# Loading the first four modulation pieces by rows instead of by columns

**Profile.** One profiled execution on the slowest core, in us unless ns is written; L12 is line 12 of the kernel. 1 busy time (PEld: TensorE's weight loads), 2 busy tenths in 40 slices (PEclk: granted clock), 3 DMA queues, 4 the chain that ended last, 5 costly groups with the idle time before them and its releaser, 6 DMA issues. The chain is left out here.

```text
span 2746.3 us, 39870 instructions
## 1 busy us (share of the span) xinstructions
PE 2482.5 (90%) x16940; PEld 1530.3 (56%) x16940; DVE 902.2 (33%) x1540; ACT 517.9 (19%) x964; POOL 95.5 (3%) x64
## 2 busy tenths in 40 slices
PE   6999999889989988999479999998898999799993
PEld 3546654554577555555345466546545775555552
DVE  2246412431558222111212553124406582311102
ACT  2133302310133021101020332022102230210100
POOL 0000000100022000000000000001000210000000
PEclk8999999999979989999789999998999899799996
DMA  7221053103411251999452211321143012539992
GB/s 244 99 103 62 1 184 107 47 31 126 154 42 47 92 220 69 407 419 414 163 195 87 93 61 62 138 92 46 62 150 126 20 57 83 215 137 411 417 388 100
DMA packets 144997, 409.94 MB, mean 149 GB/s; under 512 B 9447, under 2 KB 37095, under 8 KB 136105
## 3 DMA queue, kind: packets, MB, share of 16 engines
q1 hardware_dynamic: 128744, 388.37, 37.4%
q10 hardware_dynamic: 14336, 12.59, 1.4%
q0 software_dynamic: 1728, 6.29, 0.7%
HBM read 388.59 MB, written 18.64 MB: 148 GB/s over the span
## 5 line engine op out<-in xcount | busy, mean ns | idle before, releaser
L296 PE MATMUL ps<-hT,ring 128*128 128x384 f32 x1344 | 460.8, 503 | 25.7 <-ACT hT L417 12.1
L296 PEld LDWEIGHTS ps<-hT,ring 128*128 128x128 f32 x1344 | 262.1, 197 | 211.2 <-issue 38.8
L296 PE MATMUL ps<-ring,hT 128*128 128x512 f32 x768 | 336.8, 599 | 3.9 <-PEq L1197 3.9
L296 PE MATMUL ps<-arena,ring 128*128 128x384 f32 x768 | 251.3, 489 | 12.1 <-DVE arena L479 8.1
L296 PEld LDWEIGHTS ps<-ring,hT 128*128 128x128 f32 x768 | 147.2, 192 | 192.6 <-issue 191.5
L296 PEld LDWEIGHTS ps<-arena,ring 128*128 128x128 f32 x768 | 146.0, 191 | 115.5 <-issue 16.6
L1666 PE MATMUL ps<-ring,arena 128*32 128x256 f32 x3072 | 169.1, 380 | 4.6 <-DVE arena L1878 4.6
L328 PE MATMUL ps<-cst,arena 128*128 128x128 f32 x492 | 88.2, 336 | 92.6 <-DVE arena L1918 33.5
L1666 PE MATMUL ps<-arena 128*32 128x256 f32 x3072 | 169.1, 380 | 0.0
L328 PEld LDWEIGHTS ps<-cst,arena 128*128 128x128 f32 x492 | 71.4, 174 | 122.2 <-DVE arena L1918 36.0
L1666 PEld LDWEIGHTS ps<-ring,arena 128*32 128x32 f32 x3072 | 97.9, 110 | 71.7 <-DVE arena L1878 5.8
(11 more groups left out here) (267 smaller groups left out, 2641.2 us busy)
## 6 DMA issues: line engine op xcount, KB each, us to landing
ring<-in_e_w SPq DMA_DIRECT2D x48, 2048.0 KB, 14.4
arena<-in_e_w SPq DMA_DIRECT2D x48, 2048.0 KB, 15.4
ring<-in_w_in SPq DMA_DIRECT2D x36, 2048.0 KB, 8.5
ring<-in_w_ada SPq DMA_DIRECT2D x24, 2048.0 KB, 7.9
ys_rows<-arena ACTq DMA_DIRECT2D x128, 96.0 KB, 9.7
ring<-in_a_wo SPq DMA_DIRECT2D x4, 2048.0 KB, 11.6
ring<-in_b_wo SPq DMA_DIRECT2D x4, 2048.0 KB, 8.4
ring<-in_c_wo SPq DMA_DIRECT2D x4, 2048.0 KB, 8.5
```

The source lines that it names most:

```text
L296: ins = pe.matmul(out, a, b, start=(i == 0), stop=(i == len(pairs) - 1))
```

**Timings so far.**

| | us |
|---|---|
| median of three runs | 2749.82 |
| lowest, highest | 2743.71, 2752.22 |
| profiled execution, its own time | 2748.14 |
| profiled execution, span | 2746.3 |
| TensorE matmul busy in the span | 2482.5 (90%) |
| TensorE weight load busy (overlaps) | 1530.3 |
| VectorE busy | 902.2 |
| ScalarE busy | 517.9 |

**Reference program.**

```python
def modulation(cvec, w, b):
    m = jax.nn.silu(cvec) @ w + b
    return m.reshape(m.shape[:-1] + (6, D_MODEL))

def ada_rmsnorm(x, w, shift, scale):
    return rmsnorm(x, w) * (1.0 + scale) + shift

def trunk_layer(x, cvec, P, l, ctx_kv, gla0, ssd0, rope):
    m = modulation(cvec, P['w_ada'][l], P['b_ada'][l])
    h = ada_rmsnorm(x, P['norm1'][l], m[:, None, 0], m[:, None, 1])
    mix, ... = mixer_sublayer(h, P, l, ctx_kv, gla0, ssd0, rope)
    ...
```

**Change tried.** Chunks 0 to 3 now each hold 256 rows (two row blocks) of all 2048 columns, instead of all rows of 512 columns. Each of TensorE's four column groups makes one piece of 512 columns, and the sum over the rows runs on in one PSUM bank through all four chunks. One copy takes the bank to SBUF, four matmuls against parts of the identity give the features of all four pieces, and one addition adds the bias. A new semaphore tells when the first chunk has been read, for the load of chunk 3; the loads of chunks 4, 5 and 6 wait for the whole sum.

```diff
@@ -123,7 +123,7 @@
             "qk_ready", "gla_state_in", "scaled_state", "state_ready", "o_ready", "conv_ready",
             "xbc_ready", "ssd_state_in", "diff_ready", "decayed_ready", "mask_ready", "xw_ready",
             "yoff_ready", "y_ready", "merged_ready", "chosen_ready", "iota_in", "sums_ready", "cleared", "starts_ready", "picked", "tokens_in", "hidden_ready", "moe_ready", "stored",
-            "sil_ready", "slots_ready", "rows_ready",
+            "sil_ready", "slots_ready", "rows_ready", "slab_read",
             "act_step", "dve_step", "pool_step")
         sem = {n: ctx.enter_context(nc.semaphore(n)) for n in names}
         over_loaded = [ctx.enter_context(nc.semaphore(f"over_loaded{i}")) for i in range(3)]
@@ -240,6 +240,8 @@
             for base, col, m in ((W_GB, GATES + D, 2), (W_GC, GATES + 2 * D, 2), (W_BV, BV, 2), (W_OG, OG, 2)):
                 for i in range(m):
                     cols[base + i] = (col + 512 * i, 512)
+            if n < ADA_FIRST:
+                return kpn(w_ada, l)[:, 2 * n:2 * n + 2, 0:512 * ADA_FIRST], 2, 512 * ADA_FIRST
             if n in W_ADA:
                 c = 512 * W_ADA.index(n)
                 return kpn(w_ada, l)[:, :, c:c + 512], KD, 512
@@ -271,7 +273,9 @@
         def load_weights(sp, l, n0, n1):
 
             for n in range(n0, n1):
-                if n >= RING:
+                if n == RING:
+                    sp.wait_ge(*following(sp, "slab_read"))
+                elif n > RING:
                     sp.wait_ge(*made(last_use[n - RING]))
                 if n >= W_MOE:
                     load_expert(sp, n - W_MOE, l, 0)
@@ -376,6 +380,21 @@
                                     start=(i == 0), stop=(i == 1))
             ins.then_inc(*makes(("mr", n)))
             last_use[c] = ("mr", n)
+
+        def modulation_slab_pe(pe, n):
+
+            w = weights(pe, n, 2, 512 * ADA_FIRST)
+            out = claim(pe, "mr_first") if n == 0 else bank("mr_first")
+            for i in range(2):
+                k = 2 * n + i
+                for g in range(ADA_FIRST):
+                    ins = pe.matmul(out[32 * g:32 * g + 32, :], scond[:, k, :], w[:, i, 512 * g:512 * g + 512],
+                                    start=(k == 0), stop=(k == KD - 1))
+            if n == 0:
+                ins.then_inc(*counts("slab_read"))
+            if n == ADA_FIRST - 1:
+                ins.then_inc(*makes("mr_first"))
+            last_use[n] = "mr_first"
 
         def modulation_features_pe(pe, n, rows):
 
@@ -555,7 +574,7 @@
         stat = carve(24192, 2, NKT * H_A)
         sq_heads = carve(24320, H_A, QK)
         rope_tmp = carve(20992, 4, H_A, ROPE // 2)
-        mod_rows = carve(0, ADA_FIRST, 512)
+        mod_rows = carve(0, 512)
         sq_x = carve(17920, KD, T)
         sq4 = m_flat[:, 0:QL // P * T].rearrange("p (a b) -> p a b", b=T)
         sq2 = m_flat[:, 1536:1536 + KVL // P * T].rearrange("p (a b) -> p a b", b=T)
@@ -578,9 +597,14 @@
                     for n in range(ADA_FIRST):
                         if n == 2:
                             square_sum(pe, "n1", sq_x, KD)
-                        modulation_pe(pe, n)
-                    for n in range(ADA_FIRST):
-                        modulation_features_pe(pe, n, mod_rows[:, n, :])
+                        modulation_slab_pe(pe, n)
+                    pe.wait_ge(*read("mr_first"))
+                    m = claim(pe, "mod_first")
+                    pick_rows = ident.rearrange("p (g v) -> p g v", v=32)[:, :, 0:2]
+                    for j in range(4):
+                        ins = pe.matmul(m[:, 8 * j:8 * j + 8].rearrange("p (g v) -> p g v", v=2), mod_rows[:, P * j:P * j + P],
+                                        pick_rows, start=True, stop=True)
+                    ins.then_inc(*makes("mod_first"))
                     pe.wait_ge(*following(pe, "h_ready", 2))
                     feature_major(pe, W_CQ, "cq", hT)
                     feature_major(pe, W_CKV, "ckv", hT, 2)
@@ -721,13 +745,16 @@
                 @block.vector
                 def _(dve):
                     dve.wait_ge(*following(dve, "params_in", 64))
-                    for n in (0, 1):
-                        modulation_rows_dve(dve, n, mod_rows[:, n, :])
                     dve.wait_ge(*following(dve, "root_ready"))
-                    for n in (2, 3):
-                        modulation_rows_dve(dve, n, mod_rows[:, n, :])
-                    for n in range(ADA_FIRST):
-                        modulation_dve(dve, n)
+                    dve.wait_ge(*made("mr_first"))
+                    dve.tensor_copy(mod_rows, bank("mr_first")).then_inc(*reads("mr_first"))
+                    dve.wait_ge(*read("mr_first"))
+                    dve.wait_ge(*made("mod_first"))
+                    modg = mod.rearrange("p s k c -> p (s k) c")[:, 0:4 * ADA_FIRST, :].rearrange("p (g j) c -> p g j c", j=4)
+                    dve.tensor_tensor(modg, bank("mod_first")[:, 0:32].rearrange("p (j g v) -> p g j v", g=4, v=2),
+                                      vec[:, V_BADA:V_BADA + 4 * ADA_FIRST].rearrange("p (g j) -> p g j", j=4)
+                                      .unsqueeze(3).broadcast_to([P, ADA_FIRST, 4, 2]), ALU.add).then_inc(*reads("mod_first"))
+                    dve.wait_ge(*read("mod_first"))
                     amplitude(dve, 0, V_N1)
                     norm_dve(dve, 0)
                     dve.wait_ge(*made("krdt"))
```

**Forecast.** The prediction took a serial chain at each layer's head, where TensorE waits, as the bound. Gains of 4 us in layer 0 and 2.8 us in layer 1, some 6 to 7 us, gave 2743.5 us, range 2738 to 2749 us.

**Outcome.** About level: a run takes 0.27% less time than it did.

The changed kernel takes 2740.53 us (median of eight executions, 2738.66 to 2741.68), the kernel before, timed beside it, 2748.82 us: a ratio of 0.9973, 95% interval 0.9963 to 0.9982, so by the ratio about 7.4 us or 0.27% less (the medians lie 8.3 us apart). Timed once more it took 2743.0 us beside 2746.76 us for the kernel before, ratio 0.9985 (0.9976 to 0.9993), some 4 us less. Of all executions behind this document one, of the kernel before with fewer features, took 5700.68 us, about twice the others; why is not known, and its kernel's ratio leaves it out (without it that kernel's median is 2742.56 us).

A forecast was written before the change was run, and what follows sets the result against it.

The forecast's parts named there:

- The chain, as predicted: Head of each layer: TensorE waits for the fourth piece's weights, matmuls, copy, features and normalisation; shortening this is on the path.
- That term: Feature matmuls at each layer's head: about 1 us instead of 4.04, starting after one full copy; net about 2 us per layer.
- The step that failed: Layer 0's head: projection loads held back leave the transfer lanes to the fourth piece, which lands earlier, worth 2.7 us.
- The price of the late loads: First projection's weights, asked for later, land near 44.0 us against input 43.3 in layer 0, 1405.6 against 1405.2 in layer 1.
- The feared 16 us: Strongest way to end slower: three loads starting at once make the projection's load take 16 us; both layers start 4 us later.
- The sum: Both layer heads together: 4 us earlier projection start in layer 0 and 2.8 us in layer 1, some 6 to 7 us.

**Why the time came out as it did.**

**The main cause.** The chain from the last modulation matmul to the scaling of the input got shorter, because four feature matmuls do what sixteen did. In layer 0 the time from the end of the fourth piece's matmuls to the start of the amplitude, the factor that scales the input, fell from 4.28 us (38.10 to 42.38) to 2.32 us (36.26 to 38.58), and in layer 1 from 5.13 us (1397.55 to 1402.68) to 2.31 us (1397.45 to 1399.76): 4.8 us in sum. A second profile of the changed kernel has 2.3 us in both layers. Two runs show that this chain sets the time, though neither has the size of the change itself. With the four feature matmuls of the changed kernel repeated to sixteen the kernel took 2746.85 us, 0.9998 of before; there the chain took 6.66 and 5.45 us, longer than before, as all sixteen stood behind the full copy and took 5.40 us in layer 0. With a quarter of the feature matmuls in the kernel before, on the old loads and layout, it took 2742.84 us, 0.998 of before; there the chain took 1.67 us in each layer, 6.1 us less in sum. That kernel leaves the features of the other columns at zero; its time outside the two heads (a head is a layer's start up to its first projection) stayed within that of the others.

**The chain, as predicted.** The prediction took the head of each layer to be a chain in which TensorE waits, put the features at about 1 us instead of 4.04, and expected 2 us net per layer. The features took 1.06 us and the net was 1.96 us in layer 0. In layer 1 it was 2.82 us, since there the sixteen had taken 4.90 us, at a granted clock of 0.74 against 0.90 in layer 0. That term was undersized by 0.8 us.

**The step that failed.** The prediction held that the fourth piece would land earlier because the projection loads, held back, leave it the lanes, and put 2.7 us on that in layer 0. It did land earlier, by about 2.6 us (at 33.5 against 36.1 us), but not for that reason. With the projection loads released early again, while the fourth chunk was still under way, it was there at 33.7 us all the same, 8.6 us after its issue, where it took 8.2 us with them held back and 11.4 us in the kernel before; the kernel took 2742.77 us. What made it earlier was the length of the runs: rows of 2048 columns move in runs of 8 KB at 422 to 424 GB/s, where 512 columns made runs of 2 KB at 387 to 392 GB/s, and the chunks ahead of it in the queue move faster as well. Fetched in runs of 2 KB again, by four transfers a chunk and with the projection loads still held back, the changed kernel had its fourth chunk's matmuls start only at 35.38 and 35.96 us in two profiles, about as in the kernel before (36.18 us). The transfers that were issued after it did not slow it. The Trainium skill, DMA: Bandwidth & Descriptors, in "Queues, rings and completion order", says that each DMA engine takes its descriptors in ring order; these traces agree, with 8.6 us beside 8.2. The section "Why small descriptors are slow (HBM only)" of the same page of the Trainium skill tells of a fixed overhead per packet; the two rates, 387 to 392 against 422 to 424 GB/s, agree with that in direction.

**What the earlier landing was worth.** Of the 2.6 us the matmuls of the fourth piece kept 1.84: they ended at 36.26 instead of 38.10 us, because the third chunk's matmuls now stood in front of them until about 34.4 us. Those had begun later than before, at 32.62 against 31.51 us. The first two chunks' matmuls had started at 21.48 instead of 21.01 us and taken 5.85 instead of 5.21 us, at a granted clock of 0.50 from 24 to 26 us where the kernel before had 0.94. In the second profile the fourth piece ended at 36.57 us, 1.53 us earlier than before. The changed kernel with its runs cut back to 2 KB bounds it from the other side: its head of layer 0 was 1.05 and 1.2 us longer than that of the unaltered one. It took 2747.14 us beside 2743.0, more than its heads explain, but 1.3 and 2.25 us of that arose at the layer boundary, where twelve transfers had to be issued instead of three. So the earlier landing is the second share of the gain, 1 to 2 us in layer 0, behind the 4.8 us of the features. In layer 1 the prediction expected nothing from it, and nothing can be told: from the layer's first matmul to the end of the fourth piece's it took 15.05 us before, 15.60 and 14.12 us in two profiles of the changed kernel.

**The price of the late loads.** The prediction held that the projection's weights, issued only after the fourth chunk, would come nearly level with the normalised input, at 44.0 against 43.3 us. They did: the projection started at 44.32 us, ended by ScalarE's input, and in a second profile of the same kernel at 44.76 us, ended by the weights. From the amplitude to the projection it took 5.74 us in both layers before and 5.74 to 5.87 us in the changed kernel, so the late loads cost at most 0.13 us a layer. The feared 16 us didn't come; the first of these loads landed 7.7 to 7.9 us after its issue.

**The sum.** Forecast were 6 to 7 us; the two heads, from start to first projection, are 6.0 and 7.0 us shorter in two profiles, and 1.3 and 0.4 us of that go at the boundary between the layers. The timings were 7.4 and 4.1 us shorter by their ratios. That the sum came out as forecast is in part luck: the features gave 0.8 us more than their term and the landing, whose cause was wrong, 0.9 us less. The rest is scatter: outside the heads and the boundary all kernels do the same work, yet between single profiles it took from 2642.1 to 2648.5 us. In the first profile of the changed kernel, layer 1 behind its head was 4.75 us shorter than before; in the second it was 0.23 us longer. The granted clock goes with such differences: from 2120 to 2200 us it was 0.91 in the first profile of the changed kernel, 0.88 in the second and 0.85 before. That one causes the other is not shown. So the part of the time that doesn't come from the heads is not laid to the change. The boundary grew from 24.08 us to 25.35 and 24.48. In the first profile 0.8 us of this lie in two branches of TensorE's sequencer between the layers (6.88 and 6.72 us, before 6.52 and 6.28); why they took longer stays open.

**What to carry to other kernels.**

Where a normalisation waits for a small product, count the instructions between the last weight's arrival and the first use, not only the bytes: twelve short matmuls off a serial chain gave most of what this change gave. Look also at what they wait for: with features that start along with the last copy the chain took 1.67 us, with features behind one full copy 2.3. When a layout changes, the length of its contiguous runs changes with it; here that moved a landing by 2.4 us (36.1 to 33.7), and holding the later loads back by 0.2 (to 33.5). For effects of a few microseconds compare stretches between landmarks, since the same work outside them differed here by up to 6.4 us from one profile to another.

**What the runs showed that was not expected.**

Issuing was not always free at the layer boundary. Three loads in runs of 2 KB took 4.53 us to issue at the end of layer 0 in the kernel before, three in runs of 8 KB 1.41 us, twelve smaller ones in runs of 2 KB 10.12 us. The last delayed the next layer by 2.25 us, while the first had not (24.08 us from the last work of layer 0 to the first matmul of layer 1, against 24.48 with 8 KB). The traces show why. The issuing engine, SyncE, and TensorE must both have reached the end of a code block before the next layer begins, and TensorE's sequencer spends some microseconds at a branch in that block. In the kernel before, and with twelve loads:

```profile
L1956 PEldq COMPARE_BRANCH  x1: 6520/6520/6520, 1364.9 to 1364.9; - x1
L1988 PEldq COMPARE_BRANCH  x1: 5080/5080/5080, 1362.0 to 1362.0; - x1
```

Before, the branch was over at 1371.4 us and the issuing, from 1364.20 us on, at 1368.7, so it was hidden. With twelve loads the branch was over at 1367.1 us and the issuing, from 1361.37 us on, only at 1371.5.
